# A decoder layer on eight cores: loads, waits and side work of the mask, queries, keys and first norm are put in another order

**Profiler page.** How to read it: one execution, slowest core, us unless ns; L and a number is a source line. 1 busy time by engine, 2 the same in 40 slices (tenths; PEclk the granted TensorE clock), 3 DMA queues, 4 the chain that set the end, 5 groups by cost and what they waited for, 6 DMA issues and landing times.

```text
span 705.5 us, 9288 instructions; the slowest of 8 cores (696.3 to 705.5 us)
## 1 busy us (share of the span) xinstructions
PE 667.8 (95%) x3202; PEld 513.3 (73%) x3202; DVE 446.9 (63%) x821; ACT 360.4 (51%) x582; POOL 144.4 (20%) x371
## 2 busy tenths in 40 slices
PE   4999999989959998999999999999999999999995
PEld 3888888878859996766544666557778888888884
DVE  4867488994748674877526998244856454545336
ACT  4735576774255454878776433373524434344330
POOL 0057456550014222222213300010000000000001
PEclk9999999999979999999999999999999999999998
DMA  8933121254262219300000047004537555555101
GB/s 252 302 103 118 60 90 59 91 164 110 77 205 99 76 30 210 66 1 2 0 1 2 0 150 301 1 1 179 227 137 276 181 189 179 182 179 178 60 1 60
DMA packets 23711, 81.21 MB, mean 115 GB/s; under 512 B 3312, under 2 KB 11248, under 8 KB 18288
## 3 DMA queue, kind: packets, MB, share of 16 engines
q1 hardware_dynamic: 22864, 75.37, 32.2%
q0 software_dynamic: 800, 5.24, 3.9%
HBM read 76.93 MB, written 1.05 MB: 111 GB/s over the span
## 4 chain that ended last, share of the span: by engine, by line
PE 84%; DVE 6%; DMA 5%; ACT 2%; issue 1%; POOL 1%; DVEq 0%; POOLq 0%; SPq 0%; ACTq 0%
PE bank L491 18%; PE bank L1945 15%; PE bank L1509 11%; PE bank L2008 8%; PE bank L465 4%; PE bank L1450 4%; PE bank L1497 4%; PE bank L1485 3%; PE bank L1964 3%; PE bank L1496 2%; DMA p_x_raw<-in_x_tiles 2%; PE bank L538 2%; DMA a_k<-in_consts 1%; PE bank L475 1%; DVE p_x_lo L815 1%
## 5 line engine op out<-in xcount | busy, mean ns | idle before, releaser
L2087 DVE TENSOR_TENSOR f_w_lo<-f_w_raw,f_w_hi 128x2048 fp32r<-128x2048 f32 x33 | 75.5, 2292 | 74.0 <-ACT f_w_hi L2038 73.8
L491 PE MATMUL bank<-p_w_hi,p_x_hi 128*128 128x480 f32 (+1 forms) x256 | 98.7, 386 | 11.5 <-DVE p_x_lo L815 7.9
L2038 ACT ACTIVATE f_w_hi<-f_w_raw 128x2048 fp32r<-128x2048 f32 x33 | 63.0, 1915 | 87.5 <-PE bank L1945 59.1
L1509 PE MATMUL bank<-a_p,v_all 128*65 128x512 f32 (+3 forms) x272 | 102.1, 458 | 0.0
L1567 ACT ACTIVATE a_p<-bank 128x512 f32<-128x512 f32 (+3 forms) x140 | 63.9, 468 | 68.6 <-PE bank L1497 68.2
L491 PE MATMUL bank<-p_w_hi,p_x_lo 128*128 128x480 f32 (+1 forms) x256 | 96.5, 377 | 0.0
L491 PE MATMUL bank<-p_w_lo,p_x_hi 128*128 128x480 f32 (+1 forms) x256 | 96.5, 377 | 0.0
L1485 PE MATMUL bank<-q_hh,k_t 128*128 128x512 f32 (+3 forms) x136 | 67.1, 494 | 3.7 <-DMA a_k<-in_consts 2.6
L1945 PE MATMUL bank<-f_w_lo,f_h_hi 128*128 128x512 f32 x160 | 62.5, 391 | 0.0
L491 PEld LDWEIGHTS bank<-p_w_hi,p_x_hi 128*128 128x128 f32 x256 | 48.8, 191 | 18.3 <-DVE p_x_lo L815 9.3
L1945 PE MATMUL bank<-f_w_hi,f_h_hi 128*128 128x512 f32 x152 | 60.8, 400 | 0.0
(11 more groups left out here) (306 smaller groups left out, 1442.9 us busy)
## 6 DMA issues: line engine op xcount, KB each, us to landing
f_w_raw<-in_w_all SPq DMA_DIRECT2D x37, 1024.0 KB, 5.0
p_x_raw<-in_x_tiles SPq DMA_DIRECT2D x32, 512.0 KB, 3.7
q_w_raw<-in_w_q SPq DMA_DIRECT2D x8, 656.0 KB, 11.3
a_k<-k_t POOLq DMA_DIRECT2D x5, 512.0 KB, 10.3
a_k<-in_consts POOLq DMA_DIRECT2D x5, 512.0 KB, 12.1
p_w_raw<-in_w_k SPq DMA_DIRECT2D x8, 240.0 KB, 16.4
p_w_raw<-in_w_v SPq DMA_DIRECT2D x8, 224.0 KB, 5.2
q_x_raw<-in_xq_t SPq DMA_DIRECT2D x8, 128.0 KB, 9.1
```

The source lines that it names most:

```text
L491: mm = pe.matmul(z_ps[n % 2][:, 0:cols], x_slot(xs, n)[:, k], ws[:, k, 0:cols], start=(k == 0 and i == 0), stop=(k == KT - 1 and i == 2))
L1509: pe.matmul(ps_o[n % 2][0:rows, :].rearrange("p (h q) -> p h q", h=4)[:, :, q0:q1], v, p_t[:, s % P_RING, 0:4 * (q1 - q0)].rearrange("p (h ...
L2038: act.activation(piece_hi(i), piece_raw(i), ACT.Copy).then_inc(w_hi_done, 1)
L2087: dve.tensor_tensor(piece_lo(i), piece_raw(i), piece_hi(i).bitcast(F32), ALU.subtract).then_inc(w_lo_done, 1)
```

**Timings so far.**

| What | Value |
| --- | --- |
| Time, median of 3 runs (lowest to highest) | 706.44 us (706.12 to 707.67) |
| The profiled execution: its time, its slowest core's span | 707.34 us, 705.5 us |
| Spans of the eight cores | 696.3 to 705.5 us |
| TensorE busy, VectorE busy, ScalarE busy (slowest core) | 667.8, 446.9, 360.4 us |
| First transfer of a query weight block (656 KB) with its rows (128 KB) | 1.18 to 6.79 us |
| First matmul | 10.11 us |
| Query projection, 10 to 43 us: TensorE busy, DMA share | 32.89 of 33 us, 0.93 |
| End of keys, 137 to 166 us: TensorE busy, granted clock | 26.51 of 29 us, 0.94 |
| Values and compression, 166 to 262 us: TensorE busy, granted clock | 87.40 of 96 us, 0.95 |
| Each `k_1` transfer, two per head: size; the one that TensorE waited for | 512 KB; 262.32 to 270.86 us |
| Start of attention, 262 to 282 us: TensorE busy, granted clock | 17.42 of 20 us, 0.91 |
| Attention, 282 to 480 us: TensorE busy, granted clock | 195.84 of 198 us, 1.00 |
| First norm and first gate pieces, 510 to 526 us: TensorE busy, granted clock | 14.26 of 16 us, 1.00 |
| Rest of the feed-forward up part, 526 to 642 us: TensorE busy | 116.00 of 116 us |

**Task.**

```python
def hybrid_layer(x, positions, w_in, b_in, ...):
    parts = split_columns(x @ w_in + b_in)      # queries, keys, values, indexer, gates
    # rotary on the first quarter of each query and key head
    o_dsa = dsa_mixer(dq, dk, dv, iq, iw, ik)   # top 256 keys of an index score per row, then softmax
    o_nsa = nsa_mixer(nq, kcm, vcm, ksl, vsl, kwn, vwn, gates, ...)  # compressed, selected, window
    mixed = concatenate([group_rms(o_dsa), group_rms(o_nsa)], axis=-1) * mix_gain
    h = layer_norm(ALPHA * x + mixed @ w_out, ln1_g, ln1_b)
    ffn = (silu(h @ w_gate) * (h @ w_up)) @ w_down
    return layer_norm(ALPHA * h + ffn, ln2_g, ln2_b)
```

**Change tried.**

- The first two of the eight query weight blocks are loaded, split and used in three column parts each; the positions and frequencies are loaded after the second block instead of the first.
- The low part of the index query is made ahead of, and the low part of the other queries behind, the taking of the first key tiles.
- The turns of the first two key tiles stand inside the projection of tile 4 instead of ahead of it.
- At the last key tile, the splits of the first value weights (in halves high and low) and of row tile 17, the four last rectified scores and the taking of the last key tile have another order.
- The load of the window mask, with its wait for the search to be set up, stands in the queue behind row tile 25 instead of 22.
- The `k_1` rows of the two window heads are loaded in two column halves, and TensorE waits for `k_1` at the third product of a step instead of ahead of the first.
- ScalarE's second tanh and the gates' exponential stand behind the attention's second exponential.
- In the first norm, the sums of the second row tile's first half stand ahead of the low parts of the first tile, and the fourth gate weight's low part stands behind the other half's sums.

`IN_PARTS` is 2. The load semaphores of the mixing weights are now those of the key weights, which have already counted to 32 (`W_LOADED`).

```diff
@@ -305,8 +311,12 @@
             sp.dma_start(xq_raw[:, k], ap["xq_t"][k * P:(k + 1) * P, :]).then_inc(wq_ld[k], 16)
-            sp.dma_start(wq_raw[:, k], ap["w_q"][k * P:(k + 1) * P, :]).then_inc(wq_ld[k], 16)
-            if k == 0:
+            if k < IN_PARTS:
+                for c, (lo, hi) in enumerate(QB):
+                    sp.dma_start(wq_raw[:, k, lo:hi], ap["w_q"][k * P:(k + 1) * P, lo:hi]).then_inc(wq_part_ld[k][c - 1] if c else wq_ld[k], 16)
+            else:
+                sp.dma_start(wq_raw[:, k], ap["w_q"][k * P:(k + 1) * P, :]).then_inc(wq_ld[k], 16)
+            if k == IN_PARTS - 1:
                 sp.dma_start(posi[:, :], ap["pos"]).then_inc(small_ld, 16)
@@ -336,6 +346,7 @@
                 sp.wait_ge(relu_done, len(jobs))
+            if n == TILES + 9:
                 sp.wait_ge(search_set[1], 1)
@@ -404,10 +415,10 @@
-        def augment_keys(i):
+        def augment_keys(i, lo=0, hi=SEQ, done=k_1_ld):
             own_rows, aug_rows = (slice(HEAD, P), slice(0, HEAD)) if i < 4 else (slice(0, HEAD), slice(HEAD, P))
-            pool.dma_start(k_1[i][own_rows, :], k_t[own_rows, i]).then_inc(k_1_ld[i], 16)
-            pool.dma_start(k_1[i][aug_rows, :], ap["consts"][aug_rows, CCOL["aug"]:CONST_COLS]).then_inc(k_1_ld[i], 16)
+            pool.dma_start(k_1[i][own_rows, lo:hi], k_t[own_rows, i, lo:hi]).then_inc(done[i], 16)
+            pool.dma_start(k_1[i][aug_rows, lo:hi], ap["consts"][aug_rows, CCOL["aug"] + lo:CCOL["aug"] + hi]).then_inc(done[i], 16)
@@ -443,10 +454,12 @@
         pool.wait_ge(hid_full, 2)
-        augment_keys(2)
-        augment_keys(3)
+        for i in (2, 3):
+            augment_keys(i, 0, SPAN)
         pool.wait_ge(hid_full, 3)
         pads(1, 0)
+        for i in (2, 3):
+            augment_keys(i, SPAN, SEQ, k_1_far)
         pool.wait_ge(hid_full, 4)
@@ -457,11 +470,16 @@
         def project_queries(k, T):
-            if T == 0:
-                pe.wait_ge(xq_lo_done, k + 1)
-                pe.wait_ge(wq_lo_done, k + 1)
             for c, (lo, hi) in enumerate(QB):
                 for i, (xs, ws, slot) in enumerate(((xq_hi, wq_hi, k % WQ_RING), (xq_hi, wq_lo, k), (xq_lo, wq_hi, k % WQ_RING))):
+                    if T == 0 and (c == 0 or k < IN_PARTS):
+                        if i == 0:
+                            pe.wait_ge(xq_hi_done, k + 1)
+                            pe.wait_ge(wq_hi_done, wq_parts(k, c))
+                        elif i == 1:
+                            pe.wait_ge(wq_lo_done, wq_parts(k, c))
+                        else:
+                            pe.wait_ge(xq_lo_done, k + 1)
                     mm = pe.matmul(banks[Q_BANKS[T][c]][:, 0:hi - lo], xs[:, k, T * P:(T + 1) * P], ws[:, slot, lo:hi],
@@ -577,10 +595,8 @@
             fill(n)
-        turn_keys(0)
-        turn_keys(1)
         for n in range(4, TILES):
-            project((n,))
+            project((n,), {0: lambda: turn_keys(0), 2: lambda: turn_keys(1)} if n == 4 else {})
             turn_keys(n - 2)
@@ -608,6 +624,12 @@
         def high_wq(k):
+            if k < IN_PARTS:
+                for c, (lo, hi) in enumerate(QB):
+                    if c:
+                        act.wait_ge(wq_part_ld[k][c - 1], 16)
+                    act.activation(wq_hi[:, k, lo:hi], wq_raw[:, k, lo:hi], ACT.Copy).then_inc(wq_hi_done, 1)
+                return
             act.wait_ge(wq_ld[k], 32)
@@ -708,19 +730,24 @@
             evacuate(n - 3)
+            if n == 4:
+                split_high(n - 2)
             high_x(n + 1)
-            split_high(n - 2)
+            if n > 4:
+                split_high(n - 2)
             mine = jobs_at.get(n, range(0))
-            for r in mine[:2]:
-                rectify(r)
-            if n == TILES - 1:
-                high_wv(0)
-                high_x(n + 2)
-                high_wv(1)
-            for r in mine[2:]:
-                rectify(r)
+            if n < TILES - 1:
+                for r in mine:
+                    rectify(r)
+        rectify(mine[0])
+        high_x(TILES + 1)
+        rectify(mine[1])
+        high_wv(0)
+        rectify(mine[2])
+        high_wv(1)
+        split_high(TILES - 2)
+        rectify(mine[3])
         high_wv(2)
-        split_high(TILES - 2)
         high_wv(3)
@@ -807,7 +833,12 @@
         def low_wq(k):
-            dve.wait_ge(wq_hi_done, k + 1)
+            if k < IN_PARTS:
+                for c, (lo, hi) in enumerate(QB):
+                    dve.wait_ge(wq_hi_done, wq_parts(k, c))
+                    dve.tensor_tensor(wq_lo[:, k, lo:hi], wq_raw[:, k, lo:hi], wq_hi[:, k, lo:hi].bitcast(F32), ALU.subtract).then_inc(wq_lo_done, 1)
+                return
+            dve.wait_ge(wq_hi_done, wq_parts(k, 0))
             dve.tensor_tensor(wq_lo[:, k], wq_raw[:, k], wq_hi[:, k % WQ_RING].bitcast(F32), ALU.subtract).then_inc(wq_lo_done, 1)
@@ -826,10 +857,12 @@
-        def query_low(T):
+        def index_query_low(T):
             dve.wait_ge(q_hi_done, 2 * (T + 1))
...
                               iqs[:, T, :, 0:2].bitcast(F32), ALU.subtract).then_inc(q_lo_done, 1)
+
+        def query_low(T):
@@ -963,10 +996,12 @@
         dve.wait_ge(bias_k_ld, 32)
+        index_query_low(0)
+        take(0)
+        low_x(2)
+        take(1)
         query_low(0)
-        low_x(2)
-        take(0)
-        take(1)
+        index_query_low(1)
         query_low(1)
@@ -978,31 +1013,33 @@
         split_low(1)
+        take(3)
         for n in range(FILLS + 1, 2 * FILLS, 2):
...
         dve.wait_ge(search_ld, 32)
-        take(3)
         for n in range(4, TILES):
...
             mine = jobs_at.get(n, range(0))
-            for r in mine[:2]:
-                add_index(r)
-            if n == TILES - 1:
-                low_wv(0)
-                low_x(n + 2)
-                low_wv(1)
-            for r in mine[2:]:
-                if r == mine[-1] and n == TILES - 1:
-                    take(TILES - 1)
-                add_index(r)
+            if n < TILES - 1:
+                for r in mine:
+                    add_index(r)
+        add_index(mine[0])
+        low_x(TILES + 1)
+        low_wv(0)
+        take(TILES - 1)
+        low_wv(1)
+        add_index(mine[1])
         low_wv(2)
         split_low(TILES - 2)
-        for k in range(3, 6):
-            low_wv(k)
+        low_wv(3)
+        add_index(mine[2])
+        low_wv(4)
+        add_index(mine[3])
+        low_wv(5)
         split_low(TILES - 1)
@@ -1470,8 +1512,6 @@
                     pe.wait_ge(mask_d_done[T], 1)
-                if kind != "C":
-                    pe.wait_ge(k_1_ld[key_head(kind, g)], 32)
             if s >= ST_BANKS:
@@ -1494,6 +1534,10 @@
                 pe.matmul(out[:, :, 0:b - a], mask, ident_b[:, a:b].unsqueeze(1).broadcast_to([P, 4, b - a]), start=False, stop=False, skip_group_check=True)
+            if s == plan.first[n] and kind != "C":
+                pe.wait_ge(k_1_ld[key_head(kind, g)], 32)
+                if kind == "W" and T:
+                    pe.wait_ge(k_1_far[key_head(kind, g)], 32)
             pe.matmul(out, keys_1, q_1[n % Q1_RING][:, :, q0:q1], start=False, stop=True).then_inc(st_done, 1)
@@ -1579,14 +1623,16 @@
-        act.activation(gate[:, :, :], gate[:, :, :], ACT.Exp, scale=-1.0).then_inc(gate_exp, 1)
-        act.wait_ge(hid_full, 4)
         for s in range(L):
...
                 exponential(s)
+            if s == 1:
+                tanh_values(act)
+                act.activation(gate[:, :, :], gate[:, :, :], ACT.Exp, scale=-1.0).then_inc(gate_exp, 1)
+                act.wait_ge(hid_full, 4)
             for job in between[s]:
@@ -2107,14 +2153,11 @@
-        def norm(n, dst, skip, y, g, b):
-
-            for half in range(2):
-                moments(n, dst, skip, y(half), half)
-            centre(n, dst, g)
-            dve.wait_ge(centred, n + 1)
-            dve.wait_ge(rstd_done, n + 1)
-            dve.scalar_tensor_tensor(dst, dst, rstd[:, n], mix[b][:, :], ALU.mult, ALU.add).then_inc(normed, 1)
+        def normalise(T):
+
+            dve.wait_ge(centred, T + 1)
+            dve.wait_ge(rstd_done, T + 1)
+            dve.scalar_tensor_tensor(h[:, T], h[:, T], rstd[:, T], mix["ln1_b"][:, :], ALU.mult, ALU.add).then_inc(normed, 1)
@@ -2132,19 +2175,29 @@
         dve.wait_ge(rows_ld, 64)
-        for T in range(QT):
-            if T:
-                for i in range(OUT_PIECES + 2, OUT_PIECES + FIRST_PIECES):
-                    low_w(i)
-            dve.wait_ge(*((y_full, 1) if T == 0 else (w_used, OUT_PIECES)))
-            norm(T, h[:, T], x_in[:, T], lambda half: y_bank(T, half), "ln1_g", "ln1_b")
-            if T == 0:
-                for i in range(OUT_PIECES, OUT_PIECES + 2):
-                    low_w(i)
-            for half in range(2):
-                dve.wait_ge(h_hi_done, 2 * T + half + 1)
-                ks = (slice(None), slice(4 * half, 4 * half + 4), slice(T * P, (T + 1) * P))
```

(55 more changed lines are left out.)

**Outcome.** Faster: a run takes 2.5% less time than it did.

The kernel with the change takes 688.99 us (median of 4 executions, 688.85 to 689.45); the kernel before, timed beside it, takes 707.06 us (median of 4, 706.12 to 722.55; it is 706.44 us without the longest, which the ratio leaves out). The ratio is 0.975, with a 95% interval of 0.9731 to 0.9769, or 17.7 us of 707.06. The forecast was 687 us, with a range of 680 to 697 us.

A forecast was written before the change was run, and what follows sets the result against it. TensorE, busy for 667.8 of 705.5 us, was taken to bound the kernel. Terms summing to 22.2 us, with 3 us set against them for the late mask, led to a forecast of 687 us, range 680 to 697 us.

The forecast's parts named there:

- The value stage: TensorE's 7.9 us wait for a row tile's low part closes for 7.5 us, plus 2.4 us of slow matmuls after it.
- The deduction of 3 us for a mask that comes late: Set against the gains: the mask lands about when its first reader is due; VectorE may stand there, row splits behind it.
- The last key tile: At the end of the keys: reordering closes the 2.5 us part of the wait for keys, plus an estimated 1 us of clock.
- The start: Before the first matmul: a third of a weight block lands sooner, its splits are shorter; 3 of 10.1 us counted.
- The small key and query moves: In the key and query work: the smaller moves together give 1 us.
- The start of attention: Loading 1 MB instead of 2 MB ahead closes the 2.6 us wait for additional rows, plus an estimated 1 us of clock.
- The norm: In the norm: its sums fill VectorE's wait and close 1.2 of 1.4 us.
- The rival: VectorE stands at the late mask in several tiles, the clock falls more often: 712 us; chance of any slower time 0.03.

**Why the prediction was right, and where its terms missed.**

**The main cause.** The SyncE queue issues the loads in program order, and one item in it, the window mask, waited 8.9 us for the threshold search to be set up. This is its wait on core 1 of the kernel before, and the chain behind it (start, length, what), cut at `...`:

```profile
SPq L339 <- DVE halves L894: 8.9, 1, 8.9
```

```profile
187.78 0.25 DVE halves L894
...
188.11 0.33 SPq L340
...
188.49 0.42 SPq L344
...
188.96 10.26 DMA p_x_raw<-in_x_tiles
```

The rows behind it came late: row tile 23 was issued at 188.96 us, and at 178.65 us in the kernel after. On the slowest core TensorE stood idle for 7.9 us, and its next twelve matmuls ran at half their rate. With only the mask's wait and load moved, three row tiles later in the queue, the kernel took 698.8 us, a ratio of 0.9867. That is 9.4 us of the 17.7 us that the ratio of the whole change makes. Put back alone in the changed kernel, they brought it to 697.6 and 698.5 us. Both show in the same place: from the last index matmul to the first scan matmul the cores took 22.3 to 27.7 us before, 17.3 or 17.4 us with the mask moved, alone or with the rest, and 23.6 to 26.9 us with it put back. The wait is the larger part: with it put back without the load, cores at full clock took 692 us in the median against 685.85, where wait and load together gave 693.5 us. The Trainium skill, "DMA: Bandwidth & Descriptors", section "Anatomy of one DMA — SWDGE (gpsimd) path", states that DMA engines do not wait on semaphores, and that such a wait happens at the engine that issues the transfer. The trace agrees, for transfers that SyncE issues: the wait of 8.9 us is SyncE's, and the row load behind it is issued only after its end.

**The value stage was forecast at 9.9 us** (7.5 of idle time and 2.4 of slow work) and gave 10.4 us on the core that had been slowest. Before the change, the twelve matmuls after the idle time had taken 4.82 us, 402 ns each, against 203 ns later: the lower of two levels, 1.2 and 2.4 GHz. The granted clock of the stretch around it rose from 0.85 to 1.00. The Trainium skill, "TensorE: Matmul & The Clock Gate", section "Part 1: The HAM clock gate", names the same two levels, and that idleness leads to the lower one; the trace agrees, with 402 against 203 ns.

**The deduction of 3 us for a mask that comes late was the step that failed.** The mask was expected to land late and VectorE to stand there with row splits behind it. The waiting was there, 2.0 to 3.9 us on seven of the eight cores, but almost none of it reached TensorE. On core 0, the slowest after the change, VectorE's waits from 150 to 240 us (what waited for what, total, times, longest) are in part these:

```profile
DVE p_x_lo L846 <- ACT p_x_hi L640: 4.3, 1, 4.3
DVE v_junk_e L939 <- DMA a_win<-in_masks: 3.9, 1, 3.9
```

and the chain that ended last passes through the mask there (start, length, what):

```profile
189.43 6.38 DMA a_win<-in_masks
...
199.06 1.15 DVE p_x_lo L846
200.21 0.04 issue
200.25 2.72 PE bank L509 x12
```

VectorE stood 3.9 us for the mask, with a row split behind it, as was feared. But TensorE still had a split row tile to work on, and waited only 0.4 us there, on cores 0 and 3, and not at all on core 1. From the first scan matmul to the compression core 0 took 48.6 us and core 1 47.8 us, so the late mask cost the slowest core 0.8 us at most.

**The last key tile was forecast at 3.5 us** (2.5 of idle time, 1 of clock). It gave 2.7 us on core 1, and the median core lost 1.75 us when only this order was put back. The wait for the last key tile went, but the low split of the tile before it now comes later, and TensorE waits 1.7 us for that and 0.3 us for a value weight. What pays all the same on core 1 is partly the clock: from 137 to 173 us it is 1.00 with the new waits, and was 0.95 with the old one.

**The start was forecast at 3 us** and gave 2.3 us at the first key matmul, and 2.05 us on the median core by undoing it alone. The first matmul came 3.6 us earlier, and 1.0 us of that was lost at once to a wait for the third weight block's low part, a whole block.

**The small key and query moves were forecast at 1 us** and gave 0.2 us. The turning of two key tiles no longer waits 0.9 us for the last filled query, only 0.2 us, but the tile after them now waits 1.3 us for its split.

**The start of attention was forecast at 3.6 us** (2.6 of idle time, 1 of clock) and gave 2.7 us on core 1: the 2.6 us wait for the additional key rows is gone, and behind it a 0.7 us wait for the compressed keys shows. **The norm was forecast at 1.2 us** and gave 1.4 us: its whole wait went. Neither was tried alone. Core 1 was the core that gained most at the start of attention: from the first compression matmul to the output projection the eight cores took 224.7 to 227.4 us before and take 224.7 or 224.8 us now, and from 262 to 282 us only two of them had a clock below 1 before.

**The sum.** The terms came to 22.2 us, and core 1 gained 19.7 us; less the deduction, 19.2 us were forecast. Terms that were too large by 2.5 us and a deduction that was too large by 3 us on this core cancelled, so that the forecast came within 2 us is in part luck. The time fell less than core 1, by 18.2 us between the two profiled executions, because another core is the slowest now. The terms were read from the slowest core, and the median core gained less, 15.5 us: with the mask, the last key tile or the weight parts put back one at a time it lost 7.65, 1.75 and 2.05 us, and the other 4 us belong to the parts that were not tried alone, the norm's 1.4 us among them, or to how the parts meet. The rival, a time of 712 us with VectorE holding rows back in several tiles, did not come about: one tile was late, by 0.4 us, on two cores.

**What to carry to other kernels.**

When a queue of transfers serves several stages, look for an item in it that waits for computation, and put it behind the loads that a busy engine needs next, as late as its own first reader allows. A stop of the engine that bounds the kernel costs its length and, where its clock falls, the slow work behind it. Do not price a wait that a change moves to another engine at its full length: ask how far that engine runs ahead. And where the metric is that of the slowest core, take the terms of the sum from that core, but expect the next slowest to set the end.

**What the runs showed of the hardware.**

- The same load took very different times on the eight cores of the kernel before. The mask was issued at 186.6 us on core 0 and at 188.1 us on core 1, and row tile 23, issued next but one, landed 5.69 us after its own issue on core 0 and 10.26 us after it on core 1. TensorE's wait for it was 3.3 to 7.9 us on the eight cores. It looks like the eight cores' transfers meeting, which wasn't tried by itself. Once rows came in time, the stretch with this wait took 17.3 us on each core, where it had taken 22.3 to 27.7 us. The cores' spans in the profile, which had differed by 9.2 us, still differed by 6.5 us with the mask moved alone, and by 2.5 us with the whole change.
- The slow work behind a stop does not follow from the length of the stop alone. From 137 to 173 us the kernel before had waits of 2.1 to 2.5 us for the last key tile; the mean clock of that stretch was 0.95 on six cores, and 1.00 on two whose waits were 2.1 us. With that order alone put back in the changed kernel it was 0.95 on five cores and 1.00 on three, with waits of 2.0 to 2.5 us. In the kernel after, with one of 1.7 us, it was 1.00 on all eight. So the slow work can be saved without closing the stop.
